# First mixer stage of a two-layer streaming encoder: weight tiles over both rings, and attention values and gMLP gate projected 384 columns at a time

**Profiler page.** The page is one execution under the profiler, slowest core; times in us unless marked ns, Lnnn a source line. Parts: engine busy times, 40 slices in busy tenths (PEclk is TensorE's granted clock), DMA queues, the critical chain, the costliest instruction groups (busy, mean ns, idle before and its releaser), DMA issues.

```text
span 3221.5 us, 57637 instructions; the slowest of 8 cores (3204.2 to 3221.5 us)
## 1 busy us (share of the span) xinstructions
PE 2894.4 (90%) x15818; PEld 1365.9 (42%) x15818; DVE 2046.2 (64%) x4480; ACT 1730.0 (54%) x3486; POOL 1316.1 (41%) x1481
## 2 busy tenths in 40 slices
PE   4488789978899999999999999999999999999997
PEld 2244344434444444444444444444444444444443
DVE  3356656666476575857577585757667585757663
ACT  2256446465365655637475554737465564747463
POOL 0136435255154352616244241625345261626342
PEclk7689899989999999999999999999999999999999
DMA  7357675676754544444454534444454544434343
GB/s 180 89 123 170 142 196 148 153 170 172 180 171 133 181 134 135 138 134 150 121 190 128 182 126 132 143 137 138 125 180 139 169 130 138 147 121 150 120 151 118
DMA packets 157023, 474.00 MB, mean 147 GB/s; under 512 B 17880, under 2 KB 20390, under 8 KB 156582
## 3 DMA queue, kind: packets, MB, share of 16 engines
q1 hardware_dynamic: 141990, 422.74, 40.9%
q0 software_dynamic: 14720, 47.59, 9.3%
HBM read 452.71 MB, written 65.12 MB: 161 GB/s over the span
## 4 chain that ended last, share of the span: by engine, by line
PE 63%; DVE 14%; issue 9%; ACT 6%; DMA 4%; POOL 3%; DVEq 0%; SPq 0%; ACTq 0%; POOLq 0%
PE psb L593 62%; DVE cc L581 4%; ACT cc L570 2%; ACT L570 1%; DVE Pn L985 1%; POOL cc L584 1%; DVE hnM L581 1%; DVE scr L581 1%; DVE gv L832 1%; POOL act L584 1%; PE psb L706 1%; DVE ast L969 1%; ACT ct L570 1%; DMA y_p<-scr 1%; DMA io<-st_m 1%
## 5 line engine op out<-in xcount | busy, mean ns | idle before, releaser
L593 PE MATMUL psb<-hnF,wsF 128*128 128x512 bf16 x5632 | 1299.1, 383 | 62.1 <-DVE fhalo L587 18.6
L581 DVE SCALAR_TENSOR_TENSOR cc<-psb,coltS,cc 128x510 f32<-128x510 f32 (+3 forms) x1188 | 804.1, 690 | 325.4 <-ACT ct L570 154.4
L593 PEld LDWEIGHTS psb<-hnF,wsF 128*128 128x128 bf16 x5632 | 545.8, 99 | 727.5 <-issue 128.6
L593 PE MATMUL psb<-act,wsF 128*128 128x512 bf16 x2816 | 664.7, 388 | 11.2 <-DVE fhalo L587 2.7
L570 ACT ACTIVATE cc<-psb,coltS 128x512 f32<-128x512 f32 (+1 forms) x792 | 498.6, 641 | 324.0 <-PE psb L593 317.7
L584 POOL TENSOR_TENSOR cc<-cc,ct 128x511 f32<-128x511 f32 (+1 forms) x396 | 472.5, 1193 | 320.5 <-DVE fhalo L587 201.7
L584 POOL TENSOR_TENSOR act<-cc 128x512 bf16<-128x512 f32 x352 | 462.3, 1318 | 146.1 <-ACT cc L570 89.6
L593 PE MATMUL psb<-hnM,wsM 128*128 128x512 bf16 x1664 | 401.6, 387 | 42.8 <-DVE hnM L581 20.0
L578 DVE TENSOR_TENSOR xT<-psb,xT 128x512 f32<-128x512 f32 (+1 forms) x288 | 180.1, 633 | 393.2 <-PE psb L593 393.0
L593 PEld LDWEIGHTS psb<-act,wsF 128*128 128x128 bf16 x2816 | 268.3, 99 | 338.7 <-issue 56.7
L584 POOL TENSOR_TENSOR cc<-cc,hcon 128x4 f32<-128x4 f32 x264 | 63.5, 241 | 835.8 <-DVE fhalo L587 793.6
(11 more groups left out here) (159 smaller groups left out, 2478.7 us busy)
## 6 DMA issues: line engine op xcount, KB each, us to landing
wsF<-im_u SPq DMA_DIRECT2D x308, 512.0 KB, 3.7
wsM<-im_m SPq DMA_DIRECT2D x168, 512.0 KB, 3.7
wsF<-im_d SPq DMA_DIRECT2D x224, 352.0 KB, 3.0
wsF<-wu POOLq DMA_DIRECT2D x44, 512.0 KB, 7.7
im_u<-wsF SPq DMA_DIRECT2D x44, 512.0 KB, 7.4
y_p<-scr SPq DMA_DIRECT2D x64, 256.0 KB, 3.7
io<-x_p SPq DMA_DIRECT2D x56, 256.0 KB, 4.6
wsM<-wm POOLq DMA_DIRECT2D x24, 512.0 KB, 7.7
```

Source lines behind the costliest of these rows:

```text
L581: V(lambda e: e.scalar_tensor_tensor(out=out, in0=in0, scalar=scalar, in1=in1, op0=op0, op1=op1), reads, writes, n, "stt", psum)
L593: ins = e.matmul(o, lhsT=l_, rhs=r_, start=st, stop=sp_)
```

**Starting point.**

| what | us |
|---|---|
| three timed runs | 3225.46, 3413.86, 3414.59 (median 3413.86) |
| profiled execution | 3223.0 |
| its span, slowest core (core 6) | 3221.5 |
| PE busy | 2894.4 (90%) |
| DVE busy | 2046.2 (64%) |
| ACT busy | 1730.0 (54%) |
| POOL busy | 1316.1 (41%) |
| PE busy in 100 to 150 us | 20.42 of 50, granted clock 0.69 |
| PE busy in 150 to 200 us | 32.34 of 50, granted clock 0.73 |
| PE busy in 600 to 3200 us | 2447.44 of 2600, granted clock 0.98 |

**Reference program.**

```python
# D_MODEL 1024, SEQ 2048, DEPTH 2; W_ATTN = W_CONV = W_GMLP = W_POOL = 256, KV_WIDTH 128, D_FF 2816
h = rmsnorm(x, lp['g_mix'])
z = h @ lp['w_in']                                   # 2048 columns
q, k, v, c_b, c_c, c_h, g_u, g_v, p_in = jnp.split(z, split_points(), axis=-1)
o_attn = window_attention(rope(q), rope(k), v)       # v: 128 columns
o_conv = c_b * dwconv3(c_c * c_h)
o_gmlp = gelu(g_u) * (W_s @ layernorm(gelu(g_v)) + b)  # g_v: 256 columns
o_pool = multiscale_pool(p_in)
x = x + concat([o_attn, o_conv, o_gmlp, o_pool]) @ lp['w_out']
gate, val = split(causal_dwconv(rmsnorm(x, lp['g_ffn']) @ lp['w_up']))
x = x + (silu(gate) * val) @ lp['w_down']
```

**Change tried.** The scheduler's modelled DMA bandwidth goes from 230 to 290 GB/s. While the first M stage starts, mixer tiles 3 to 6 are loaded into the four slots of wsF (behind the gate) and tiles 7 and on continue in wsM. Tiles 1 and 3 are laid out anew: tile 1 holds the key columns, then 384 columns (values and gate side by side) for k = 0 and 1 and the gate's columns for k = 7; tile 3 holds 384 columns for k = 2 to 6 and the value columns for k = 7. A block is projected with seven matmuls of 384 columns and two (128 and 256) for k = 7.

```diff
-    DMA_BW = 230e3
+    DMA_BW = 290e3
...
     wm = wm.reshape(DEPTH, 8, 128, NMT, 256).transpose(0, 3, 2, 1, 4)
+    kk, vg = wm[:, 1, :, :, 0:128], np.concatenate([wm[:, 1, :, :, 128:256], wm[:, 3]], axis=3)
+    t1 = np.concatenate([kk.reshape(DEPTH, 128, 1024), vg[:, :, 0:2].reshape(DEPTH, 128, 768), vg[:, :, 7, 128:384]], axis=2)
+    t3 = np.concatenate([vg[:, :, 2:7].reshape(DEPTH, 128, 1920), vg[:, :, 7, 0:128]], axis=2)
+    wm = wm.reshape(DEPTH, NMT, 128, 2048).copy()
+    wm[:, 1], wm[:, 3] = t1, t3
...
             def wload(kind, idx):
                 n = HK * 128 if kind == "d" else 2048
-                if kind == "m":
+                fs = idx - NWM if kind == "m" and not cnt.get("started") else -1
+                if 0 <= fs < NWF:
+                    t, key, semk = wsF[fs], ("wsF", fs), f"dwf{fs}"
+                    src, img = wm_d, im_m
+                    if fs == NWF - 1:
+                        cnt["started"] = 1
+                elif kind == "m":
                     si = ring("wsM", NWM)
...
-                    S.dma("pool", lambda e: e.dma_start(out=t[:, 0:n], in_=src[idx]), semk, writes=[key], nbytes=n * 128 * 4, after=gate if kind != "m" else ())
+                    S.dma("pool", lambda e: e.dma_start(out=t[:, 0:n], in_=src[idx]), semk, writes=[key], nbytes=n * 128 * 4, after=gate if kind != "m" or fs >= 0 else ())
...
-            def proj(un, wt, wk, lo, tw, split=False):
+            def proj(un, wt, wk, lo, tw, split=False, st=256):
...
-                lst = [(b[:, 0:tw], wt[:, k * 256 + lo:k * 256 + lo + 128], hnM[:, k, 0:tw], k == 0, k == 7) for k in range(8)]
+                lst = [(b[:, 0:tw], wt[:, k * st + lo:k * st + lo + 128], hnM[:, k, 0:tw], k == 0, k == 7) for k in range(8)]
...
-                b, bk = proj(un, wkv, wkvk, 0, tw)
+                b, bk = proj(un, wkv, wkvk, 0, tw, st=128)
...
-                    lst = [(b[0:nt, 0:128], hnM[:, k, col0:col0 + nt], wkv[:, k * 256 + 128:k * 256 + 256], k == 0, k == 7) for k in range(8)]
-                    lst += [(b[0:nt, 128:384], hnM[:, k, col0:col0 + nt], wgv[:, k * 256:(k + 1) * 256], k == 0, k == 7) for k in range(8)]
-                    MMS(lst, HNM + [wkvk, wgvk], [bk], 8 * (0.07 + 0.12))
+                    lst = []
+                    for k in (0, 7, 1, 2, 3, 4, 5, 6):
+                        h_ = hnM[:, k, col0:col0 + nt]
+                        if k == 7:
+                            lst.append((b[0:nt, 0:128], h_, wgv[:, 1920:2048], False, False))
+                            lst.append((b[0:nt, 128:384], h_, wkv[:, 1792:2048], False, False))
+                        else:
+                            w_ = wkv[:, 1024 + k * 384:1408 + k * 384] if k < 2 else wgv[:, (k - 2) * 384:(k - 1) * 384]
+                            lst.append((b[0:nt, 0:384], h_, w_, k == 0, k == 6))
+                    MMS(lst, HNM + [wkvk, wgvk], [bk], 7 * 0.165 + 0.21)
```

**Estimate beforehand.** TensorE was taken to bound the kernel from 600 us on, the three weight slots the first mixer stage. From 3223 us, 27 for the start and 4 for the projection were subtracted: 3192 us, range 3168 to 3222.

**Effect.** Faster: a run takes 3.8% less time than it did.

| what | before | after |
|---|---|---|
| profiled execution, us | 3223.0 | 3102.8 |
| its span, slowest core, us | 3221.5 | 3101.3 |
| all timed runs, us | 3223.3 to 3414.59 | 3100.25, 3102.8, 3264.38, 3478.24 (median 3183.59) |
| ratio after to before | 1 | 0.9619, 95% interval 0.9578 to 0.966 |

The kernel is 3.8% faster. The upper times of both kernels are executions in which the cores of a die ran at a lower granted clock; the ratio leaves them out, so the time to set beside 3223.0 is 3102.8, and not the median. The gain is 120 us; 31 were forecast.

The account below looks back on a forecast made before the run.

Parts of the forecast that it names:

- The new bandwidth in the scheduler's model: Whole kernel: the scheduler's modelled 290 GB/s reorders work everywhere, faster or slower; counted as nothing.
- The two tile waits in the start: First mixer stage: TensorE's waits for convolution and pooling tiles, 9.8 and 9.6 us, both go; about 19 us.
- 8 us of pooling and gMLP idling: First mixer stage: pooling chain and gMLP run under the convolution's matmuls, saving 8 of 15 us of TensorE idling.
- The projection, 2 to 6 us: Projection, 64 blocks: column count unchanged, so only 0.03 to 0.1 us a block; 4 us counted.
- FFN tiles that load late: First FFN: its first tiles load only at about 110 us, but it starts near 205 us; nothing counted.
- The other side: First FFN: new order and late FFN tile loads stall it by as much as was won; about 3235 us.

**Why the prediction was right in direction and far too small.**

The main cause of the measured outcome is the scheduler's modelled DMA bandwidth. With that one number at 290 instead of 230 GB/s, and the same operations in another order (and in other PSUM banks, which the scheduler picks with the order), the kernel's span fell from 3221.5 to 3137.7 us (ratio 0.9745), 84 us; putting it back in the changed kernel took 55 of the 120 us away again (ratio 0.9795 instead of 0.9619). The second cause is the mixer tiles in the FFN's slots: alone they took the span to 3169.8 us (ratio 0.9832), 52 us, 51 of which are in the start. The two overlap in the start, since both bring the convolution's and pooling's tiles forward: 51 and 38 us alone, 55 together. The projection of 384 columns is the smallest part, 0.4% alone. On top of the other two it may be worth up to 19 us (spans of 3119.9 without it and 3101.3 with it, from two chips), all behind the third FFN stage; the ratios (0.964 and 0.9619) do not resolve it.

The forecast was 3192 us, 31 less than 3223; measured were 120 less, 3102.8 us, which lies well below the range of 3168 to 3222, in a class (faster by over 2%) that had been given a chance of 0.1. The direction was right. FFN stages are counted below in the order in which they run; the first and the third are those of unit 0 in the first and the second layer. Point by point:

- "The new bandwidth in the scheduler's model reorders work everywhere, with either sign; nothing counted." This is the step that failed: a term put at nothing, which measured 84 us alone. Both signs did occur, but they did not cancel. With the bandwidth alone the start became 38 us shorter and the FFN stages in which a layer's weights are cast for the first time 26 and 41 us shorter; the second FFN stage became 3 us longer, and from the fourth on 18 us were lost again. The trace before had the signs of it: PE busy 39 to 44 of each 50 us from 200 to 400 us at a granted clock of 0.89 to 0.93, and 350.61 of 400 at 0.94 from 600 to 1000 us, beside 0.97 to 1.00 later on, with the DMA engines busy for 0.57 to 0.72 only. A stretch with neither PE nor DMA full, in a kernel whose order is computed from modelled durations, is a stretch in which the model may be wrong. The prediction looked at the waits of the start and not at that stretch.
- The two tile waits in the start, 9.8 and 9.6 us, and 8 us of pooling and gMLP idling, 27 us. The mechanism was right in the main: both waits are gone. But of the 9.8 us the trace puts 8.01 down to VectorE's work for the sample's gMLP and 1.41 to the tile. The size was off, and this is the second term that was mis-sized: the start is 57 us shorter, and the slots alone give 51. More moved forward than was counted: the pooled products run at 100.0 and 110.5 us instead of 160.1 and 172.4, so the pooling chain lies beside the attention's work, and PE's mean granted clock in the start was 0.85 instead of 0.74. The clock had no term in the forecast; 16 of the 57 us are busy time of PE.
- The projection, 2 to 6 us from 0.03 to 0.1 us a block. The column count was the right measure, and the gain in matmul time is at its lower end or below: a group of nine matmuls holds PE for 1.30 us where sixteen held it for 1.32, about 1 us over 64 blocks. Alone the projection took 11 us off all the same, by another way than was forecast: the third FFN stage became 16.4 us shorter and the others together some 5 longer, through the scheduler: the shorter modelled block changed its plan for the second and third stage from 450.1 to 438.8 us. With the bandwidth at 290 the plan for these two stages is the same with or without the projection (390.5 and 390.2 us), and so are the measured stages (405.9 and 405.5 us). What it may add there lies later.
- Nothing counted for FFN tiles that load late. Right: the first FFN matmul waited 0.54 us, for VectorE and not for a tile, and the first FFN stage got 28 us shorter.
- The other side, 3235 us through a stalled first FFN, did not come.

How a wrong bandwidth in a plan costs time on the chip is seen best in the first FFN stage. Before, 213 matmuls that aren't the FFN's stood between the first up-projection and the first down-projection, and this stretch took 157.8 us with PE idle for 25.2. With 290 GB/s there were 130, and it took 117.9 us with 10.0 idle; 14 of these 40 us came back in the rest of the stage, to which mixer work had moved. Neither stretch has a wait of PE for a weight tile of 1 us or more. A likely reading is that the engines run their queues in the planned order, so a mixer matmul that the plan had put into an expected DMA wait holds up an FFN matmul that was ready, while it waits itself for ScalarE or VectorE. The third FFN stage doesn't fit this alone: there PE waited 10.7 us for up-projection tiles before, and with 290 for at most 0.3. No run isolates either; what is shown is that the order makes the difference, where, and in which direction. At 400 GB/s an opposite fault appears: a kernel 30 us slower than at 290, with 17.6 us of waits for mixer tiles in the first FFN stages, so the number is worth tuning from both sides. No value between 230 and 290, or between 290 and 400, was run.

**What to carry to other kernels.**

In a kernel ordered by a cost model, a constant of the model is a tuning parameter like a tile size; compare the plan's length of each stage with the measured one. Where the plan is as long as the measurement or longer and neither PE nor DMA is full, as here at 230 GB/s, suspect the plan itself. Look for such a stretch before calling a reordering neutral, and look at the later stages too: what an order wins in one stretch it can in part only move or lose in another, here 18 of 102 us. Two fixes that free the same wait don't add up: here 52 and 84 us alone made about 102 together.

**What the runs showed that was not expected.**

- The chip kept the pace of a pessimistic plan almost exactly: 443.4 us measured in the second and third FFN stage for 450.1 planned at 230 GB/s, where the order of 290 took 405.2.
- Less idle time of PE went with a higher clock. In the third FFN stage the granted clock was 0.91 before and 0.98 with the bandwidth alone, and PE's busy time fell by 15.2 us (205.09 to 189.90). The stage had 41 matmuls fewer out of 1440, which explains 9 us of it at most (41 times 0.2155 us, the spacing of matmuls of 512 columns in steady state).
- Splitting 3072 columns over 16 or over 9 matmuls made no difference that the trace can show (1.32 and 1.30 us), so the weight loads of the sixteen were hidden, though eight of these matmuls have only 128 columns.
- The new bandwidth had a price. From the start of the fourth FFN stage to the last up-projection matmul the kernel took 2268.2 us before and 2286.1 with 290 GB/s alone, and the plan itself was longer there (2193.2 and 2218.9 us), which could have been read before the run.
